# Four reordered stage transitions, a later softmax division, and weight buffers of seven loaded and three split instead of five and four

### What does this kernel compute?

```python
S, D_MODEL, D_FF = 256, 2048, 5632

def masked_softmax(s, mask):
    s32 = jnp.where(mask, s, NEG)
    e = jnp.where(mask, jnp.exp(s32 - jnp.max(s32, -1, keepdims=True)), 0.0)
    return e / jnp.maximum(jnp.sum(e, -1, keepdims=True), 1e-30)

def first_block(x, ...):
    h = rmsnorm(x, norm_attn)
    o_a, o_b, o_c = dilated_mixer(h @ w_in ...), moba_mixer(...), nsa_mixer(...)
    x = x + concatenate([o_a, o_b, o_c]) @ w_out
    h = rmsnorm(x, norm_mlp)
    a, g = split(causal_conv3(h @ w_up))           # 2 x 5632 columns
    return rmsnorm(x + (silu(g) * a) @ w_down, norm_final)

def second_block(h, p, ...):
    n = rms_norm(h, attn_norm)
    h = h + (g_attn * mla_branch(n) + g_rnn * rglru_branch(n)) @ w_out
    h = h + peer_ffn(rms_norm(h, ffn_norm), ...)   # top 16 of 16384 experts, 8 heads
    h = h + sigmoid(rms_norm(h, ple_norm) @ w_ple_gate) * (p @ w_ple_proj)
    return rms_norm(h, final_norm)
```

### Which lines change?

Six edits. At the start, the halves of all 16 input tiles are made before any square of the norm, and the third weight piece is split after the first four squares instead of after all sixteen. In every softmax, the division by the sum is taken out of `front` into a step of its own, `shares`, which VectorE meets after the scores of the next job. One weave, that of the dilated heads, transposes two rounds behind the scores instead of one. The feed-forward network takes its 44 column tiles as 4, 8, 8, 8, 8, 8 instead of 8, 8, 8, 8, 8, 4. The 256 KB of `p` for the last gate is loaded and halved ahead of the expert scores instead of behind them. The weight ring has seven loaded buffers and three split pairs instead of five and four.

```diff
@@ -3,8 +3,8 @@
 from contextlib import ExitStack
 
 S = 256
-NRAW = 5
-NSPL = 4
+NRAW = 7
+NSPL = 3
 COLS = 1024
 NEG = -1e30
 LOW = -3.0e38
@@ -380,12 +380,12 @@
             raised(N1, k, xt[k])
         if c < 2:
             step("early", c, c)
-        for k in range(4 * c - 4, 4 * c):
-            if c:
-                squared(N1, k, xt[k])
-    for k in range(12, 16):
-        squared(N1, k, xt[k])
-    step("early", 3, 3)
+    low(N1)
+    for c in range(4):
+        for k in range(4 * c, 4 * c + 4):
+            squared(N1, k, xt[k])
+        if c < 2:
+            step("early", 3 + c, 2)
     ht = scale(N1, 4)["keys"]
     tq, tk, tv = [None] * 12, [None] * 12, {}
 
@@ -490,7 +490,7 @@
     def weave(jobs, front, back, fillers, lag=2):
         todo = [list(f) + [0, None][len(f) - 2:] for f in fillers]
         rounds, total = len(jobs) + lag + 1, sum(f[1] for f in todo)
-        now = [None]
+        now, behind = [None], []
 
         def advance(n, most, due):
             while most > 0 and (todo or now[0]):
@@ -511,10 +511,14 @@
                 back(jobs[n - lag - 1])
             if lag <= n < len(jobs) + lag:
                 transposed(jobs[n - lag])
+            if 0 < n <= len(jobs):
+                behind.append(jobs[n - 1])
             if n < len(jobs):
                 while any(f[3] is not None and f[3] <= n for f in todo + [now[0]] * (now[0] is not None)):
                     advance(n, 1, True)
                 front(jobs[n])
+            while behind:
+                step("shares", behind.pop(0))
             left = sum(f[1] for f in todo) + (now[0][1] if now[0] else 0)
             advance(n, left - total * (rounds - 1 - n) // rounds, False)
         while todo or now[0]:
@@ -583,7 +587,7 @@
         todo.append((to_k(D["w_in"], 22 + j, j, room), 2))
         if j % 2:
             todo.append((to_v(3 + j // 2, 128 * (j - 1), room), 4))
-    weave(jobs, front, back, todo, 1)
+    weave(jobs, front, back, todo, 2)
 
     step("mark", "h_read")
     h_free = [("P", "h_read"), ("V", "h_read")]
@@ -658,27 +662,25 @@
                 step("clear", n, zero, ("ff", n))
         later(1, joined)
 
-    def down(c, f, keys, N=None):
+    def down(c, first, f, keys, N=None):
         m = len(keys)
         flush()
         for n in range(16):
-            go(residual([D["w_down"][n, :, c * COLS:c * COLS + m * 128]], f.ap, keys, n))
+            go(residual([D["w_down"][n, :, 128 * first:128 * (first + m)]], f.ap, keys, n))
             if N and n:
                 prepare(N, n - 1, xt[n - 1])
         step("mark", f"down{c}")
         f.free = [("P", f"down{c}")]
 
-    before = None
+    before, first = None, 0
     for c in range(6):
         f, keys = FF.next(), []
-        ffree = list(f.free)
-        for k in range(8 if c < 5 else 4):
-            if k == 0:
-                ffree = list(f.free)
-            up(8 * c + k, f, k, keys, ffree)
+        ffree, m = list(f.free), 4 if c == 0 else 8
+        for k in range(m):
+            up(first + k, f, k, keys, ffree)
             if k == 1 and before:
                 down(*before)
-        before = (c, f, keys)
+        before, first = (c, first, f, keys), first + m
     flush()
     step("mark", "ups")
     N4 = prenorm("gfa", XT, 16, H, [("P", "ups")], twice=("norm_final", RT, [("V", "ups")]))
@@ -923,6 +925,7 @@
     hsm = al(8)
     ppT = [al(S) for _ in range(2)]
     step("load_sk")
+    step("load_pp")
     tpq = [None] * 16
 
     def to_pq(n):
@@ -995,11 +998,9 @@
 
     go(to_pq(0))
     go(to_pq(1))
-    together([(to_pq(n), 2) for n in range(2, 16)] + [(scores_of(e), 2) for e in range(128)], heads_in(), 0.6)
-    step("load_pp")
     for k in range(2):
         step("halves", ("pp", k), PQ, k, ppT[k], [("pp_in",)])
-
+    together([(to_pq(n), 2) for n in range(2, 16)] + [(scores_of(e), 2) for e in range(128)], heads_in(), 0.6)
     GA = Ring([Slot([work[:, 2048 * i + 1024 * j:2048 * i + 1024 * j + 1024].rearrange("p (g t) -> p g t", t=S)
                      for j in range(2)], i) for i in range(3)])
     for b in GA.slots:
@@ -1964,12 +1965,16 @@
                 q.wait_ge(*V.now())
                 if len(parts) == 1:
                     e.tensor_scalar(c[:, 3:4], c[:, 0:1], -scale, None, ALU.mult).then_inc(*V.up(("mx", id_)))
-                    q.wait_ge(*done(("e", id_, 0)))
-                    e.reciprocal(c[:, 7:8], c[:, 4:5]).then_inc(*V.up())
                 else:
                     e.tensor_reduce(c[:, 3:4], c[:, 0:len(parts)], AX, ALU.max, negate=True
                                     ).then_inc(*V.up(("mx", id_)))
-                    q.wait_ge(*done(("e", id_, len(parts) - 1)))
+            elif k == "shares":
+                job = s[1]
+                parts, c, id_, nk = job["parts"], job["c"].ap, job["id"], (job["i"] + 1) * 128
+                q.wait_ge(*done(("e", id_, len(parts) - 1)))
+                if len(parts) == 1:
+                    e.reciprocal(c[:, 7:8], c[:, 4:5]).then_inc(*V.up())
+                else:
                     e.tensor_reduce(c[:, 7:8], c[:, 4:4 + len(parts)], AX, ALU.add).then_inc(*V.up())
                     q.wait_ge(*V.now())
                     e.reciprocal(c[:, 7:8], c[:, 7:8]).then_inc(*V.up())
```

### Where does the old version spend its time?

The page is one execution under the profiler, slowest core; times in us unless marked ns, Lnnn a source line. Parts: engine busy times, 40 slices in busy tenths (PEclk is TensorE's granted clock), DMA queues, the critical chain, the costliest instruction groups (busy, mean ns, idle before and its releaser), DMA issues.

```text
span 4046.0 us, 66982 instructions
## 1 busy us (share of the span) xinstructions
PE 3886.3 (96%) x28202; PEld 3645.7 (90%) x28202; DVE 2491.1 (62%) x4328; ACT 1870.9 (46%) x2717; POOL 651.0 (16%) x474
## 2 busy tenths in 40 slices
PE   7999999999999899997999999999999999999998
PEld 6877889999999888887999999999999888888878
DVE  4465566666666666766555567777545455555566
ACT  3333355445444555555444445555444344444454
POOL 1000010000000300000000138888810000000011
PEclk8999999999999899998999999999999999999999
DMA  5523346666666444444665668888876677777754
GB/s 168 165 87 127 103 142 218 209 217 218 212 195 186 136 145 141 125 142 130 184 187 184 187 179 194 206 204 199 213 236 204 201 230 240 229 239 230 239 161 136
DMA packets 266348, 743.46 MB, mean 184 GB/s; under 512 B 60413, under 2 KB 87453, under 8 KB 265918
## 3 DMA queue, kind: packets, MB, share of 16 engines
q1 hardware_dynamic: 215358, 688.69, 54.6%
q0 software_dynamic: 50688, 50.49, 6.0%
HBM read 703.23 MB, written 35.83 MB: 183 GB/s over the span
## 4 chain that ended last, share of the span: by engine, by line
PE 89%; DVE 4%; ACT 4%; issue 1%; DMA 1%; POOL 1%; SPq 0%; DVEq 0%; ACTq 0%; POOLq 0%
PE ps L1255 64%; PE ps L1439 18%; PE ps L1264 2%; DVE spl L1809 2%; PE ps L1364 2%; ACT sph L1532 1%; PE ps L1392 1%; PE ps L1374 1%; POOL total L2174 0%; DVE t L1820 0%; ACT hcat L1543 0%; DVE t L2070 0%; DMA raw<-in_w_in 0%; ACT L1637 0%; DMA raw<-in_w_kdup 0%
## 5 line engine op out<-in xcount | busy, mean ns | idle before, releaser
L1255 PE MATMUL ps<-hcat,sph 128*128 128x256 f32 x11840 | 2174.9, 287 | 55.7 <-DVE spl L1809 13.1
L1532 ACT ACTIVATE sph<-raw 128x1024 fp32r<-128x1024 f32 (+1 forms) x1292 | 1331.2, 1033 | 1625.8 <-PE ps L1255 1170.6
L1809 DVE TENSOR_TENSOR spl<-raw,sph 128x1024 fp32r<-128x1024 f32 (+1 forms) x1292 | 1550.7, 1202 | 737.6 <-ACT sph L1532 734.7
L1255 PEld LDWEIGHTS ps<-hcat,sph 128*128 128x128 f32 x11840 | 1867.4, 194 | 75.4 <-issue 36.5
L1255 PE MATMUL ps<-hcat,spl 128*128 128x256 f32 x5920 | 1688.3, 285 | 0.0
L1255 PEld LDWEIGHTS ps<-hcat,spl 128*128 128x128 f32 x5920 | 1148.4, 194 | 0.0
L1439 PE MATMUL ps<-sph,t 128*128 128x512 f32 x2048 | 646.6, 397 | 9.5 <-DVE t L2145 9.5
L1255 PE MATMUL ps<-t,sph 128*128 128x256 f32 x3488 | 630.1, 283 | 16.0 <-DVE t L1746 10.8
L1255 PEld LDWEIGHTS ps<-t,sph 128*128 128x128 f32 x3488 | 541.1, 190 | 21.0 <-DVE t L1746 11.7
L2197 POOL DMA_INDIRECT gates_scratch<-t x256 | 477.4, 1865 | 124.1 <-issue 75.3
L1255 PE MATMUL ps<-t,spl 128*128 128x256 f32 x1744 | 493.6, 283 | 0.0
(11 more groups left out here) (244 smaller groups left out, 2262.4 us busy)
## 6 DMA issues: line engine op xcount, KB each, us to landing
raw<-in_u_dense SPq DMA_DIRECT2D x256, 512.0 KB, 4.7
raw<-in_peer_v SPq DMA_DIRECT2D x256, 512.0 KB, 4.6
raw<-in_w_up SPq DMA_DIRECT2D x176, 512.0 KB, 4.5
raw<-in_w_down SPq DMA_DIRECT2D x80, 512.0 KB, 4.3
raw<-in_w_in SPq DMA_DIRECT2D x52, 512.0 KB, 4.3
gates_scratch<-t POOLq DMA_DIRECT2D x32, 512.0 KB, 3.2
raw<-in_w_xr SPq DMA_DIRECT2D x32, 512.0 KB, 3.8
raw<-in_w_yr SPq DMA_DIRECT2D x32, 512.0 KB, 3.8
```

Source lines behind the costliest of these rows:

```text
L1255: ins = e.matmul(o, lhsT=a[c][:, j * 128:(j + 1) * 128], rhs=L["x"][d][:, n, :], start=k0 + j + c + d == 0, stop=k0 + j == last and c == 1)
L1532: e.activation(spl_ap[p["spl"]][0][:, 0:p["n"]], raw_ap[p["raw"]][:, 0:p["n"]], ACT.Copy).then_inc(*A.up(("hi", s[1])))
L1809: e.tensor_tensor(l[:, 0:p["n"]], raw_ap[p["raw"]][:, 0:p["n"]], h[:, 0:p["n"]].bitcast(fp32), ALU.subtract).then_inc(*V.up(("lo", s[1])))
```

### What were the times without the change?

| | before |
|---|---|
| median of 3 runs | 4053.97 us (4049.72 to 4054.42) |
| the profiled execution: its own time | 4047.91 us |
| the profiled execution: span in the trace | 4046.0 us |
| TensorE matmuls, busy | 3886.3 us, 96% of the span, 28202 matmuls |
| VectorE, ScalarE, GpSimd busy | 2491.1, 1870.9, 651.0 us |
| mean granted TensorE clock | 0.978 of full speed |
| data moved | 743.46 MB, 184 GB/s mean |
| chain that ended last | TensorE 89%, VectorE 4%, ScalarE 4%, issue 1%, DMA 1%, GpSimd 1% |

### What was expected?

TensorE was taken to set the time, its matmul count unchanged, so only idle or low-clocked stretches could give time. Terms: 10 + 6 + 5 + 8 + 5 - 8 = 26 us, from 4054 to 4028 us, range 3998 to 4058.

### Faster or slower?

Run time stayed within half a per cent, down by 0.23%.

| | before | after |
|---|---|---|
| median of 12 runs | 4051.95 us (4047.70 to 4061.14) | 4043.16 us (4037.45 to 4047.05) |
| ratio, 95% interval | | 0.9977 [0.9969, 0.9985] |
| the profiled execution: time, span | 4047.91, 4046.0 us | 4038.16, 4036.4 us |
| TensorE busy, mean granted clock | 3886.3 us, 0.978 | 3881.6 us, 0.982 |

The change makes the kernel 8.8 us faster, a third of the 26 us that were forecast. Runs of one kernel scatter by some 5 us either way, so differences of a few microseconds between two traces count only where the same stage shows them again.

The account below looks back on a forecast made before the run.

Parts of the forecast that it names:

- The shorter split ring: In the latent attention, high copies are late by themselves, so one piece less of lead shows on TensorE: 8 us lost.
- The dilated heads: Dilated heads lose 9 us idle and 7 us per 100 us to the clock; later division and longer lag return 8 us.
- The division in the latent attention: In the latent attention, VectorE stands 23.5 us waiting for exponentials; 5 us of it counted as gain.
- Two more loaded buffers: In the weight ring, two more loaded buffers hide most of the 5.4 us wait for a key weight: 5 us gained.
- the earlier halves and split at the start: At the kernel's start, the earlier third split is followed by a fourth that must wait for the first pair: nothing gained.
- The feed-forward network: At the last feed-forward product, 24 matmuls per tile let TensorE cover GpSimd's sums: 10 us gained.
- The early load of `p`: Before the expert values, loading and halving early saves 7 us, of which 1 us comes back at ScalarE: 6 us net.
- The rival named in the prediction: In the latent attention, half of 67 low halves come later, losing 40 us: 4060 us; chance of slower 0.13.

### Why was the prediction wrong: the direction held, the size did not?

The forecast was 4028 us, faster by 26 us; measured were 4043.2 us, ratio 0.9977 [0.9969, 0.9985]. The main cause is the ring of split weight pairs, three instead of four. With four pairs and five loaded buffers, and all other edits in place, the kernel took 4026.5 us, ratio 0.9936 [0.9920, 0.9953]: those edits are worth about 25 us, and the rings with three pairs take 9.5 to 16.6 us of it back (4036.0 to 4043.2 us in four measurements). With five loaded buffers on both sides the fourth pair alone makes 9.5 us.

- **The shorter split ring, forecast at 8 us lost: the step that failed by size.** The mechanism was named: in the latent attention ScalarE's high copies hardly wait for a free pair, they are late by themselves, so one piece less of lead shows on TensorE. The chain of waits bears this out, with the copies behind evacuations, tanh functions and exponentials of the recurrence, but it shows more than was forecast. TensorE's waits for low halves there rose from 1.2 us to 32 us, its idle time in all, since other waits were covered, from 53.1 to 64.7 us, and the stage from 416.4 to 430.6 us (426.6 to 430.7 us over six traces with three pairs, 416.4 and 416.6 us with four). The forecast also left out the dilated heads, which went from 123.9 to 126.6 us and came back to 123.6 us with four pairs. That the lost lead is what costs is argued from the chain of waits; no kernel with four pairs and a delayed order was tried. Against the place in memory speaks that five loaded buffers instead of seven, which moves the split ones, left the stage at 430.6 us and its waits unchanged.
- **The dilated heads, forecast to gain 8 us from the later division and the longer lag: this step failed by mechanism.** The forecast took TensorE's idle time there for the price of the division and of the early transposition, and read a granted clock of 0.93 from a stretch that reaches beyond the stage; in the stage it was 0.96, and with four pairs it still is. With four pairs the stage took 123.6 us, as before, although VectorE's 11.9 us of waits for exponentials were gone from it. TensorE's 13 us of idle time there are mostly 16 waits of about half a microsecond for VectorE to read the scores (7.3 us before, 7.7 us with the edits and four pairs), between products that share a single bank for scores. Neither edit touches that. A second bank was not tried.
- **The division in the latent attention, forecast at 5 us: nothing.** VectorE waited 23.5 us for exponentials there, and the wait vanished with the edit; put back alone, it returned, and the kernel took 4043.7 us, against 4043.2 us with the later division. It was idle time of an engine that TensorE did not wait for at that moment.
- **Two more loaded buffers, forecast at 5 us: nothing.** The wait on the chain did shrink: the four traces with five loaded buffers have two waits for key weights, of 5.4 to 5.9 and 3.6 to 3.8 us, and the four with seven have one, of 3.7 to 3.8 us. But TensorE gained nothing by it: with seven it stood 3.0 to 4.1 us for a GELU of ScalarE that comes behind the copy of that weight, with five 0.3 us. Side by side, seven took 4041.4 us and five 4038.3 us, which their intervals do not tell apart. The first stretch of the kernel, which holds these waits, varied by 8 us between traces of the same order (169.4 to 177.4 us), more than the wait itself. For the same reason the earlier halves and split at the start, forecast at nothing, show neither a gain nor a loss.
- **The feed-forward network, forecast at 10 us: right in size, with one row misread.** With the short block of columns first and a full one last, each of the last tiles gives TensorE 24 matmuls instead of 12, and GpSimd now waits about 1.0 us before most of its sums instead of falling behind. TensorE's wait for the last sum fell from 10.7 to 5.1 us; it is not gone. The stage with its norm went from 781.3 to 772.2 us, and to 770.8 us with five loaded buffers and four split pairs. The forecast took the 24 matmuls at 1387.9 us in the kernel before for the last tile of the feed-forward product. They are the first product of the second block, which starts when that sum is done, and the feed-forward product itself began at 1350.7 us, not at 1355.6 us. A new wait is included: 1.9 us for a low half up to 684.8 us, among the first of the down products (0.5 us with four pairs).
- **The early load of `p`, forecast at 6 us net: right in kind and too small, 9.2 us net.** The gap before the expert values went from 9.55 to 2.30 us, the score stage in front grew from 830.65 to 831.20 us, and the values themselves became 2.5 us shorter. That last part was not foreseen: after the long gap TensorE began at a granted clock of 0.73 and did 33 matmuls in 10 us; after the short gap it did 43 at 1.00.

The forecast therefore carried 18 us that did not exist (8 + 5 + 5) and a loss that was too small. What was real lies in three places: with four pairs the feed-forward network was 10.5 us shorter than before, the gap 7.3 us and the expert values 4.3 us, 22 us where the forecast had 16. That the kernel with the longer split ring lands at 4026.5 us does not confirm the 4028 us: that sum reached its figure by other terms. The rival named in the prediction, that the ring costs this stage 40 us and makes the kernel slower, had the right cause at nearly three times its size (its 67 is the number of VectorE's waits; the stage has 112 low halves); alone, in the kernel before, the rings of seven and three did make it slower, 4060.3 us, ratio 1.0021 [1.0011, 1.0030].

### What carries over to other kernels?

When memory is moved from one ring of buffers to another, look at which ring gives the lead where engines are late by their own order: a ring whose buffers are hardly waited for (5.5 us in a 416 us stage) can still be the one that matters, because its depth fixes how early the work stands in each engine's program. An idle time in the profile is worth something only if the bounding engine waits at its end: count the bounding engine's own waits first, by what ended them. At a change of stage, an early load can gain the gap and also what the clock would lose behind it, here 7.2 and 2.5 us.

### What did the runs show of the hardware?

Behind 9.55 us without matmuls, the first 10 us of the expert values ran at a granted clock of 0.73, a mixture of the levels 1.2 and 2.4 GHz, and held 33 matmuls, about 0.43 us apart up to 3194.8 us and 0.23 us apart from there; behind 2.30 us they ran at 1.00, all at 2.4 GHz, and held 43. The stage became 2.5 us shorter. The Trainium skill, in "TensorE: Matmul & The Clock Gate", Part 1, says that TensorE's default state is throttled and that activity releases it; the trace agrees, as the clock was low after the long gap and full after the short one.

Executions of the changed kernel differed by up to 10 us (4037.5 to 4047.1 us over 12 runs). Part of this lies at the start: the first 965 matmuls ended between 169.4 and 172.0 us in the two traces of the changed kernel.
